# The four streamed conditioning-matrix blocks are multiplied one place earlier in a projection stage

## The diff under test

`ada_mm(2)` moves from behind round 12 to behind round 9, and the other three groups move up as well: block 3 from behind round 15 to behind round 12, block 4 from behind round 17 to behind round 15; block 5 stays behind round 18. Blocks 4 and 5 swap slots. The copies, transposes and additions move along, and so do ScalarE's outgoing transfers behind round 10, which now stand behind the copy of block 2. The issue of block 2's transfer, when round 8 begins, stays. The transpose of the forget rows gets a wait for the addition of block 2, as the two share a PSUM bank.

```diff
-        ADA_SLOT = {2: 0, 3: 0, 4: 1, 5: 0}
-        ADA_FREE = {2: 2, 3: 3, 4: 2, 5: 4}
-        ADA_IN = {2: 2, 3: 3, 4: 5, 5: 4}
+        ADA_SLOT = {2: 0, 3: 0, 4: 0, 5: 1}
+        ADA_FREE = {2: 2, 3: 3, 4: 4, 5: 2}
+        ADA_IN = {2: 2, 3: 3, 4: 4, 5: 5}
...
             load_ada(2)
             sp.wait_ge(ring_free[0], 2)
             load_ada(3)
+            sp.wait_ge(ring_free[0], 3)
+            load_ada(4)
             sp.wait_ge(ring_free[1], 1)
-            load_ada(4)
-            sp.wait_ge(ring_free[0], 3)
             load_ada(5)
...
             act.wait_ge(S["logf_pre"], 1)
             proj_round(8)
+            ada_evac(2)
             proj_round(10)
...
             proj_round(12)
-            ada_evac(2)
             key_rows_out(0)
+            ada_evac(3)
             proj_round(14)
             set_queries(0).then_inc(S["q_set"], 1)
-            ada_evac(3)
+            ada_evac(4)
             proj_round(16)
-            ada_evac(4)
             proj_round(18)
...
             proj_round(11)
+            mod_add(2)
             v.wait_ge(S["lf_tp"], 1)
...
-            mod_add(2)
+            mod_add(3)
             proj_round(15)
...
-            mod_add(3)
             proj_round(17)
...
                 if m == 2:
+                    pe.wait_ge(S["fg_v"], 1)
+                if m == 3:
                     pe.wait_ge(S["lf_ev"], 1)
...
             def forget_rows():
                 pe.wait_ge(S["f_ready"], 2)
+                pe.wait_ge(S["mod_ev"], 1)
...
             key_rows(0)
             proj_round(9)
+            ada_mm(2)
             proj_round(10)
             key_rows(1)
             proj_round(11)
+            ada_tp(2)
             forget_rows()
             key_rows(2)
             proj_round(12)
-            ada_mm(2)
+            ada_mm(3)
             proj_round(13)
             page_suffix()
-            ada_tp(2)
             proj_round(14)
+            ada_tp(3)
             proj_round(15)
-            ada_mm(3)
+            ada_mm(4)
             proj_round(16)
-            ada_tp(3)
             proj_round(17)
-            ada_mm(4)
+            ada_tp(4)
             proj_round(18)
-            ada_tp(4)
             ada_mm(5)
```

## What the kernel has to compute

```python
def ada_modulation(c, w_ada, b_ada):          # c: 9 sequences x 1024, w_ada: 1024 x 6144
    m = jnp.einsum('bd,de->be', jax.nn.silu(c), w_ada) + b_ada
    return jnp.split(m[:, None, :], 6, axis=-1)   # six blocks of 1024 columns

def project(h, w_in, b_forget):               # h: 320 x 1024, w_in: 1024 x 3080
    z = jnp.einsum('bsd,de->bse', h, w_in)
    ...   # queries, keys, values of two head groups, and the forget gate
```

## Baseline

| | |
|---|---|
| time, median of 3 runs | 698.37 us (696.86 to 700.64) |
| the profiled execution | 696.86 us, its span 695.1 us |
| granted TensorE clock over the span | 0.951 of full speed |
| TensorE busy (matmuls) | 597.0 us, 86% of the span |
| TensorE busy, 80 to 87.8 us | 7.80 of 7.80 us, at clock 1.00 |
| busy share of the DMA engines, 80 to 87.8 us | 0.99, moving 309 GB/s |
| transfers of w_ada blocks 2 to 5, issue to landing | 13.6 us at least, 15.5 median, 24.6 at most |

### Its profile

How to read it: one execution, slowest core, us unless ns; L and a number is a source line. 1 busy time by engine, 2 the same in 40 slices (tenths; PEclk the granted TensorE clock), 3 DMA queues, 4 the chain that set the end, 5 groups by cost and what they waited for, 6 DMA issues and landing times.

```text
span 695.1 us, 11789 instructions
## 1 busy us (share of the span) xinstructions
PE 597.0 (86%) x4620; PEld 377.0 (54%) x4620; DVE 308.7 (44%) x796; ACT 182.3 (26%) x477; POOL 138.1 (20%) x175
## 2 busy tenths in 40 slices
PE   3989999997878999899999999699999878778830
PEld 2656566554565666665666789565555434334410
DVE  2404210213875454677453236674555333343228
ACT  3002000001863444543333116212211111111122
POOL 3200400042012234433210000313322122112110
PEclk9999999999999999999999999699999999999985
DMA  8999878949506699999997958789999999999954
GB/s 241 353 366 400 224 229 327 412 177 404 247 15 242 235 406 380 394 376 416 422 383 302 419 206 317 267 338 417 417 416 415 417 417 417 417 417 415 405 187 148
DMA packets 55004, 232.88 MB, mean 335 GB/s; under 512 B 6684, under 2 KB 15052, under 8 KB 38444
## 3 DMA queue, kind: packets, MB, share of 16 engines
q1 hardware_dynamic: 37498, 148.42, 54.8%
q0 software_dynamic: 14624, 77.41, 29.3%
q10 hardware_dynamic: 2834, 6.39, 2.6%
HBM read 221.35 MB, written 16.59 MB: 342 GB/s over the span
## 4 chain that ended last, share of the span: by engine, by line
PE 49%; DMA 21%; SPq 16%; DVE 6%; ACT 3%; issue 3%; POOL 1%; ACTq 1%; DVEq 0%; POOLq 0%
DMA ring<-cache_moba_k,v_row 11%; PE ps L2114 8%; PE ps L1806 6%; PE ps L2019 5%; PE ps L1923 5%; SPq L523 5%; SPq L522 5%; PE ps L1815 4%; DMA ring<-w 3%; PE ps L2123 3%; SPq L527 3%; DMA ring<-w_ada 2%; PE ps L1683 2%; PE ps L1700 2%; PE ps L1943 1%
## 5 line engine op out<-in xcount | busy, mean ns | idle before, releaser
L2114 PE MATMUL ps<-ring,work 128*64 128x256 f32 x704 | 86.9, 404 | 13.7 <-DMA ring<-w 13.3
L2114 PEld LDWEIGHTS ps<-ring,work 128*64 128x64 f32 x704 | 53.2, 145 | 53.3 <-issue 19.5
L1923 PE MATMUL ps<-cst,ring 128*128 128x128 f32 x512 | 61.0, 279 | 10.2 <-DMA ring<-cache_moba_k,v_row 5.4
L1570 DVE TENSOR_SCALAR work<-work 128x128 f32<-128x128 f32 x32 | 14.8, 462 | 115.3 <-ACT work L993 115.2
L1923 PEld LDWEIGHTS ps<-cst,ring 128*128 128x128 f32 x512 | 57.3, 143 | 15.5 <-DMA ring<-cache_moba_k,v_row 6.6
L1329 DVE COPY work<-ps 128x512 f32<-128x512 f32 x64 | 44.2, 691 | 24.4 <-PE ps L1923 24.4
L707 POOL DMA_INDIRECT scr_y<-work,y_row x32 | 31.3, 979 | 109.3 <-DVE work L1581 92.9
L892 ACT COPY work<-ps 128x512 f32<-128x512 f32 x64 | 37.3, 589 | 37.5 <-PE ps L1923 37.4
L1806 PE MATMUL ps<-xh,ring 128*128 128x320 f32 x160 | 44.8, 435 | 0.0
L2123 PE MATMUL ps<-ring,work 128*64 128x512 f32 x176 | 42.4, 604 | 0.0
L993 ACT ACTIVATE work<-ps 128x128 f32<-128x128 f32 x32 | 8.9, 278 | 127.5 <-PE ps L2114 127.5
(11 more groups left out here) (414 smaller groups left out, 903.2 us busy)
## 6 DMA issues: line engine op xcount, KB each, us to landing
ring<-w SPq DMA_DIRECT2D x66, 1024.0 KB, 22.2
ring<-w_ada SPq DMA_DIRECT2D x4, 4096.0 KB, 15.5
work<-w SPq DMA_DIRECT2D x15, 1024.0 KB, 22.1
xh<-w SPq DMA_DIRECT2D x10, 1024.0 KB, 21.7
ring<-w_ada SPq DMA_DIRECT2D x8, 1024.0 KB, 14.4
ring<-w_in SPq DMA_DIRECT2D x4, 1024.0 KB, 13.1
ring<-w_in SPq DMA_DIRECT2D x2, 2048.0 KB, 17.5
ring<-w_in SPq DMA_DIRECT2D x1, 4096.0 KB, 21.1
```

Of the source, the lines that this page charges most:

```text
L1570: steps = [lambda: ts(s, s, 1.0, None, ALU.add), lambda: nc.vector.reciprocal(s, s), lambda: tt(s, s, a, ALU.mult), lambda: tt(hid[:, par, ...
L1923: last = tp(ps[4 + k % 4][:, t * P:(t + 1) * P], kd[:, q, t, c * P:(c + 1) * P], ident)
L2114: last = mm(o, h_cur[:, par, c, :], w[:, c, f], start=(c == 0), stop=(c == KC - 1))
```

## A guess before measuring

TensorE, without idle time worth naming to about 168 us, was taken to bound the stage; new waits of 8.5 + 2.5 + 0.5 = 11.5 us, little given back, led to 709.5 us, range 704.5 to 713 us.

## Measured

New time over old: 1.0251, so slower.

| | before | changed |
|---|---|---|
| median | 698.68 us (696.86 to 700.64, 4 runs) | 716.25 us (714.4 to 718.18, 4 runs) |
| ratio | | 1.0251, 95% interval 1.0205 to 1.0298 |
| the profiled execution, its span | 696.86 us, 695.1 us | 714.11 us, 712.2 us |
| granted TensorE clock over the span | 0.951 | 0.939 |

A forecast was written before the change was run, and what follows sets the result against it.

The forecast's parts named there:

- main mechanism: TensorE, without idle time before, must wait for block 2, whose group moves behind round 9 while its issue stays.
- sum of 11.5 us: Added TensorE waits: 8.5 us for block 2, 2.5 us for block 3, 0.5 us for the forget rows.
- wait for block 2: Before group 2, behind round 9: 8.5 us, the block landing near 96.3 us; 11.4 us if its landing stayed.
- wait for block 3: Before group 3: 2.5 us; transfer issued about 100 us takes 17 us beside ScalarE's, groups about 15 us apart.
- wait of the forget rows for VectorE: At the forget rows, the new wait for VectorE adds about 0.5 us.
- The estimate added up the queues' mean shares: Block 2 without ScalarE's transfers: 43.8% and 21.9% of 30 us, 19.7 us, plus about 2 us for the start.
- Blocks 4 and 5 are not waited for: Before groups 4 and 5: transfers have 17 us and more, enough for the usual 13.6 to 15.5 us.
- Nothing gave the delay back: After group 4: cached keys can be issued sooner, but TensorE reads them only after the prompt's attention; little is regained.

## Afterwards

### Why the prediction was wrong

The direction and the main mechanism were right: the prediction said that moving group 2 behind round 9 makes TensorE wait for a block whose transfer is issued no sooner. The forecast of 709.5 us was 6.75 us too low, and the range up to 713 us didn't hold 716.25 us. (Its own sum of 11.5 us on top of 698.37 is 709.9; the 0.4 us are not accounted for.) The terms, by the trace of the changed kernel:

| term | forecast | measured |
|---|---|---|
| wait for block 2 | 8.5 us | 10.18 us |
| wait for block 3 | 2.5 us | 2.73 us |
| wait of the forget rows for VectorE | 0.5 us | 0.60 us |
| reduced clock in groups 2 and 3 (5.00 + 5.33 less 2 x 3.64) | not in the sum | 3.05 us |
| sum | 11.5 us | 16.56 us |

The stretch that these terms belong to, from the start of round 9 to the table rows behind round 19, grew from 72.71 to 89.24 us, by 16.53.

**The main cause of the measured loss is the wait for block 2.** In the changed kernel TensorE stood idle for 10.18 us before its group, until the transfer, issued at 73.81 us, landed 23.42 us later; group 2 then took 5.00 us instead of 3.64. With block 2 not loaded at all, its group run on data already in SBUF and block 3 issued in its place, in the same new order, the kernel took 699.33 us beside 700.11 us before: all of the loss was gone, with both waits. With group 2 alone moved in the old kernel, it took 710.86 us beside 700.11, and the stretch was 12.61 us longer, of the changed kernel's 16.53: the wait for block 2 came back whole (10.39 us), and there was none for block 3.

**The step that failed first: the clock was left out.** The prediction added idle time to an unchanged duration of the work and gave no reason for it. But the profile shows a granted clock of 0.64 in the wait for block 2 and of 0.71 and 0.68 in the groups behind the two waits, where it had been 1.00, and the groups took 5.00 and 5.33 us instead of 3.64. That is 3.05 us of the 5.1 by which the sum was short. With matmuls put into the wait for block 3, its group took 3.64 us again. The Trainium skill, in TensorE: Matmul & The Clock Gate, Part 1, says that "the default state is throttled, and activity releases the throttle"; the fall from 1.00 to 0.50 in the wait for block 2 and the 0.71 and 0.68 behind the waits agree with it. A wait doesn't always bring it about: with GpSimd's table reads held back, the group behind a wait of 3.82 us was granted 1.00.

**The step that failed second: 8.5 us for the wait of block 2, 1.7 us too little.** The prediction let block 2 land about 3 us sooner (21.7 us after its issue) once ScalarE's transfers were out of its way. They were out of its way, and it took 23.4 instead of 24.6 us, 1.2 us less; in two more kernels with them out of its way (group 2 alone moved, and the waits filled with matmuls) it took 23.6 and 24.4 us. They had hardly been in its way. In the kernel before, the first of them was issued 17.8 us after block 2's transfer (timeline of ScalarE), and most of what they moved beside it (queue q10: packets, MB, share of 16 engines) came from 94 us on, when some 140 of block 2's 1040 packets (q1) were left (DMA view, 94 to 98 us):

```profile
92.32 0.87 ACTq L799 DMA_DIRECT2D out<-work  x2
```

```profile
q10 hardware_dynamic: 331, 1.01, 68.6%
q1 hardware_dynamic: 135, 0.53, 32.1%
```

The estimate added up the queues' mean shares of 16 engines (43.8% and 21.9% of 30 us) as if all engines finished together. They don't: in the changed kernel's busy times by stretch (length, busy us of PE, PEld, DVE, ACT, POOL, then TensorE's granted clock, the DMA engines' share and GB/s), the DMA engines' share falls long before the landing at 97.2 us:

```profile
90.00:92.00 2.00, 0.00 (x0) 0.00 (x0) 0.00 (x0) 0.00 (x0) 0.00 (x0) 0.50 1.05 271
92.00:94.00 2.00, 0.00 (x0) 0.00 (x0) 0.00 (x0) 0.00 (x0) 0.00 (x0) 0.50 0.58 188
94.00:96.00 2.00, 0.00 (x0) 0.00 (x0) 0.00 (x0) 0.00 (x0) 0.00 (x0) 0.50 0.42 169
96.00:97.20 1.20, 0.00 (x0) 0.00 (x0) 0.00 (x0) 0.00 (x0) 0.00 (x0) 0.50 0.10 41
```

The share is 1.05 until 92 us, then 0.58, 0.42 and 0.10: engines stand idle while the last ones still hold pieces of block 2. In the kernel before, ScalarE's transfers filled this idle time; without them it stayed empty. The Trainium skill, DMA: Bandwidth & Descriptors, section "Why a DMA increments its semaphore by 16 and not by 1", says that the engines of one transfer finish independently and that only the full 16 means that all the data has landed; this tail of some 5 us agrees with it.

**What was right.** The wait for block 3, 2.5 us forecast and 2.73 measured, came from the shorter interval between the groups and from ScalarE's transfers, now beside it: its transfer took 17.08 us, forecast 17. That the wait fits so well is in part luck: 17 us less the forecast interval of about 15 us is 2, not the 2.5 that entered the sum, and the interval was 14.4 us. The forget rows wait 0.60 us. Blocks 4 and 5 are not waited for. Nothing gave the delay back: the cached keys were asked for sooner in the new order, at 146.01 us instead of 147.12, in spite of the lost 16 us, and the time from the table rows behind round 19 to the end became no shorter for it (542.9 us, 541.6 before).

**What stays open.** The stretch accounts for 16.53 us of the 17.1 by which the profiled spans differ (712.2 less 695.1); it began 0.7 us earlier, and what followed it took 1.3 us more, for which no cause was looked for. It wasn't shown why block 2, with GpSimd's table reads held back, still needs 17.8 us where block 5 took 12.6 in the changed kernel. The trace of that kernel has a table write beside its first 5 us and the uneven end again. The write took 0.49 of 16 engines' time from 74 to 78 us, and the share from 90 to 92 us is 0.41, so the engines that were kept by the write may be those that finish block 2 late; that is not shown, as these views don't tell the engines apart. Why the clock fell behind some waits and not behind others stays open too.

### What to carry to other kernels

Before a consumer is moved up, look at when its data lands, and whether the issue of the transfer moves up with it: here group 2 had 2.2 us to spare and was moved up by 13.6 us, while the issue stayed where it was. Price a transfer by the time that it took in this very place (24.6 us) and not by the median of its kind (15.5 us) nor by the sum of mean queue shares. Before you credit the removal of a companion, look at when it ran: ScalarE's transfers, beside the end of block 2, gave 0.2 to 1.2 us, and GpSimd's table reads, beside its middle, 5.6 us. Add the reduced clock behind the wait to a new idle time of TensorE: 1.4 to 1.7 us for each of the two waits of the changed kernel, and 0 to 2.9 us over all kernels here.

### What the runs showed of the hardware

- In one stretch a packet took longer in company. From 86 to 90 us, 143 packets of w_ada beside the table reads took 53.7% of 16 engines' 4 us, 0.24 us each; with these held back, 332 packets took 80.6%, 0.155 us each (0.537 x 64 / 143 and 0.806 x 64 / 332). From 82 to 86 us there is no such difference: 248 packets took 72.4% beside the first table reads, and 337 packets 97.1% alone, 0.19 and 0.18 us each. What sets the time of a packet isn't shown. By the Trainium skill, DMA: Bandwidth & Descriptors, section "Queues, rings and completion order", each engine takes packets from its queues in turn; the nearly equal 143 and 142 packets of the two queues from 86 to 90 us agree.
- A 4 MB transfer of a w_ada block took from 12.6 to 25.0 us from issue to landing in these kernels. With the table reads held back, block 2 took 17.8 us instead of 23.4.
- The length of a wait alone didn't tell the clock behind it. Behind waits of 2.51 and 2.73 us, during which 1.00 was granted, the group ran at 0.68 and took 5.33 us; behind one of 3.82 us it ran at 1.00 and took 3.64 us; behind one of 4.59 us at 0.54, 6.53 us, which is longer than behind 10.18 us (5.00 us).
